# Up-projections of the feed-forward stages that read their moving columns in short runs from two halves

## The chip, the core and the metric

The kernel runs on one core of a Trainium2 chip. The metric is the device time of one execution in microseconds (us). A run is one execution that is timed by itself; the profile is one more execution, recorded instruction by instruction.

## The reference

The reference runs two blocks on one sequence of 256 tokens of width 1024, in fp32. What the change touches are the five feed-forward layers: four gated ones (inner width 2816) and one with a squared ReLU (inner width 4096).

```python
def swiglu(h, w_gu, w_down):
    g, u = jnp.split(h @ w_gu, 2, axis=-1)
    return (jax.nn.silu(g) * u) @ w_down

# first block, for each of two layers
x = x + 0.5 * swiglu(rms_norm(x, ln_ffn1[i]), ffn1_w_gu[i], ffn1_w_down[i])
... a mixer (even or odd) ...
x = x + 0.5 * swiglu(rms_norm(x, ln_ffn2[i]), ffn2_w_gu[i], ffn2_w_down[i])
... a gated addition ...
# second block, one layer: a mixer, and then
h2 = rms_norm_2(x, norm2_g[l])
x = x + jnp.square(jax.nn.relu(h2 @ mlp_w1[l])) @ mlp_w2[l]
```

## The kernel before

**Stages.** The program goes through ten stages in the order ffn0, even, ffn1, ple0, ffn2, odd, ffn3, ple1, second, mlp. The feed-forward stages are ffn0 to ffn3 and mlp. Activations are held transposed: 128 partitions are a slice of 128 of the 1024 channels, and the 256 tokens are the columns. Order on each engine is the order in which its program is written; nothing schedules it afterwards.

**Two halves of every number.** All weights come in units of 128 partitions x 1024 columns (512 KB). SP streams them into a ring of three buffers `raw`. ScalarE (ACT) rounds a unit to fp32r as `w_hi` (line 456), VectorE (DVE) takes what is left of it as `w_lo` (line 464). The normed activations lie in the same form: `h[:, k, 0, :]` is the rounded part of channel slice k and `h[:, k, 1, :]` its remainder, 256 columns each and next to each other. Two such buffers exist, `h` (ffn0, ffn2) and `h_of_feed_forward`, in the code `h_two` (ffn1, ffn3, mlp).

**An up-projection unit** is `up_product` (line 496). For each of the eight channel slices it issues a pair of matmuls into one PSUM bank: `w_lo` against the 256 columns of the rounded part, accumulated in columns 0 to 255, and `w_hi` against all 512 columns (rounded part and remainder), accumulated in columns 0 to 511. The first operand of a matmul is held in the array, the second one, the moving operand, is streamed through it column by column. ACT then copies the upper 256 columns of the bank (line 896) and DVE adds them to the lower 256 (line 911).

**A turn of a gated stage** works on 128 of the 2816 inner channels: two up-projection units (gate and up, 16 pairs), then one down-projection unit of 24 matmuls of 256 columns (`a_hi` and `a_lo` moving). A turn of mlp has one up-projection unit (8 pairs) and one down-projection of 12 matmuls of 512 columns (weights moving). The first inner channels of a stage (two units in each stage) are computed by `opening`, with matmuls of 256 columns, and not by `up_product`. So `up_product` is called for 42 units in each gated stage and for 30 in mlp.

**Short runs elsewhere.** One other place reads moving columns in short runs: the triangular solver of the stage second. Its `products(l, p_)` (line 2503) streams 32 plain fp32 columns that `earlier` (line 3302) picks in runs of 2, 4, 8 or 16 with gaps of the same length, level by level; `corrections` (line 2511) streams 32 columns that lie next to each other. Both work on 64x64 parts of the array, four of them side by side, and write PSUM without gaps.

All matmuls are issued through the helper `mm` (line 475), so that nearly all of them carry that line in the profile; they are told apart by the names of their operands and their shapes.

Of the kernel before, what the change touches and what calls it, by code (L numbers as in the profile page):

```python
# [11 lines left out]
T, P, D = 256, 128, 1024  # L12
KT = D // P
NB = T // P
UNIT = 8 * P
RING = 3
# [17 lines left out]


EARLY = ("odd", "even")
EVEN_ORDER = "q0 q1 q2 z0 q3 k0 k1 z1 k2 k3 z2 v0 v1 v2 z3 v3".split()

PARAMS = [("ln_ffn1_0", 8), ("ln_mix_0", 8), ("ln_ffn2_0", 8), ("ln_ple_0", 8),
# [122 lines left out]
def as_unit(m):  # L162

    u = np.zeros((P, UNIT), m.dtype)
    k = m.shape[0] // P
    u[:, :k * P] = m.reshape(k, P, P).transpose(1, 0, 2).reshape(P, k * P)
    return u
# [10 lines left out]
def placed(w, parts):  # L178

    out = np.zeros((w.shape[0], P), w.dtype)  # L180
    for at, first, n in parts:
        out[:, at:at + n] = w[:, first:first + n]
    return out


def col_units(w, first, n):
    return [as_unit(w[:, first + i * P:first + (i + 1) * P]) for i in range(n)]
# [17 lines left out]
def stage_units(name, a):  # L205
# [9 lines left out]
    if name == "even":  # L215
# [3 lines left out]
        out.append(as_unit(placed(w, [(0, ab, 4), (32, ab + 4, 4), (64, 640, 32)])))  # L219
        for s in EVEN_ORDER:  # L220
            out += col_units(w, 672 + (4 * "qkvz".index(s[0]) + int(s[1])) * P, 1)
# [65 lines left out]
def build(nc, a_x, a_p, a_w, a_par, a_con, a_gain, out, stages=STAGES):  # L287
# [11 lines left out]
    with ctx:  # L299
# [6 lines left out]
        def sbr(name, shape):  # L306

            return ctx.enter_context(nc.sbuf_tensor(name, shape, mybir.dt.float32r))
# [9 lines left out]
        w_hi, w_lo = sbr("w_hi", [P, RING, UNIT]), sbr("w_lo", [P, RING, UNIT])  # L318
# [8 lines left out]
        ps = ctx.enter_context(nc.psum_tensor("ps", [P, 8, 512], f32))  # L327
# [73 lines left out]
        order = {s: n for n, s in enumerate(stages)}  # L401
        late = [s[:3] in ("ffn", "ple", "mlp") or s in EARLY for s in stages]
        own_norm = [s in ("even", "second") for s in stages]
# [16 lines left out]
        def sems_of(stage):  # L420
            return sem(stage + "_tensor_steps"), sem(stage + "_scalar_steps"), sem(stage + "_vector_steps")
# [3 lines left out]
        class Links:  # L425


            n = 0
# [11 lines left out]
        def nth(u, i=None):  # L440

            return u + 1 if i is None else i * TURN + (u + 1)
# [31 lines left out]
        def mm(o, lhsT, rhs, start=True, stop=True):  # L474
            return TE.matmul(o, lhsT, rhs, start=start, stop=stop, skip_group_check=True)  # L475
# [12 lines left out]
        def after_mixer(n):  # L488

            return 0 < n < len(stages) and late[n] and stages[n - 1] in ("even", "odd", "second")  # L490

        def h_of(n):

            return h_two if after_mixer(n) or stages[n] in ("even", "second") else h

        def up_product(pe, u, bank, n, i=None):

            h_ = h_of(n)

            pe.wait_ge(s_lo, nth(u, i))  # L500
            for k in range(KT):
                c_ = slice(k * P, k * P + P)
                mm(ps[:, bank, 0:T], w_lo[:, u % RING, c_], h_[:, k, 0, :], k == 0, False)
                last = mm(ps[:, bank, :], w_hi[:, u % RING, c_], h_[:, k, :, :].rearrange("p a t -> p (a t)"), False, k == KT - 1)
            last.then_inc(s_prod, 1)

        def linear(pe, u, o, i=None, norm=None, normed=None, src=None):
# [305 lines left out]
        def ffn_pe(pe, f_):  # L813
# [55 lines left out]
            def body(j, i):  # L869
                if j == 0:  # L870
                    return first_units()
                if j >= f_.bufs:
                    pe.wait_ge(s_act, count(f_, j - f_.bufs, i))
                for half in range(f_.per - 1):
                    if f_.gated or j > 1:
                        if f_.gated and j == 1 and half == 1:
                            pe.wait_ge(s_sd, f_.norm + 1)
                        up_product(pe, f_.up(j) + half, f_.bank(j) + half, f_.norm, i=i)
                if f_.gated:
                    down(j - 1, i)  # L880
                elif j == f_.n - 1:
                    down(j - 2, i)
                    last_tokens_down()
                elif j < f_.n - 2:
                    down(j - 1, i)
# [162 lines left out]
        def even_mixer():  # L1048
# [44 lines left out]
            eps_, scale = rms[:, 1:2], MLA_QK ** -0.5  # L1093
            conv_of = {6 + i: int(s[1]) + 4 * "qkv".index(s[0]) for i, s in enumerate(EVEN_ORDER) if s[0] != "z"}
            z_of = {6 + i: int(s[1]) for i, s in enumerate(EVEN_ORDER) if s[0] == "z"}
            tensor_done, scalar_done, vector_done = sems_of("even")
# [2369 lines left out]
```

## Time and profile before

| | before |
|---|---|
| time, median of 2 runs | 1746.88 us (1743.96 to 1749.81) |
| span of the profiled execution | 1751.1 us |
| TensorE matmul (PE) busy | 1694.5 us, 97% of the span |
| TensorE weight load (PEld) busy | 1574.0 us, 90% |
| VectorE (DVE) busy | 1290.8 us, 74% |
| ScalarE (ACT) busy | 995.2 us, 57% |
| read from memory | 274.59 MB, 158 GB/s over the span |

The profiled execution gives its span alone, from its first instruction to its last; it lies 4.2 us (0.24%) above the median of the two timed runs. Matmuls are pipelined: a record's own length overlaps the next record, so what a matmul costs in a dense stretch is read from the distance between starts, not from its length.

### The profile page before, as it was taken

How to read it: one execution, taken by the hardware profiler on the slowest of the kernel's cores; microseconds unless marked ns; L12 is line 12 of the kernel's file. 1: busy time of each engine (PE TensorE's matmuls, PEld its weight loads, DVE VectorE, ACT ScalarE, POOL GpSimd, SP SyncE). 2: the span in 40 equal slices, each digit the busy share in tenths (PEclk: the TensorE clock that was granted, in tenths of full speed). 3: DMA queues.
4: the chain of work that ended last, by engine and by line, in shares of the span. 5: the costliest groups of instructions: out<-in, count | busy, mean ns of one | idle time of the engine just before them, and what ended most of it. 6: DMA issues, size and time to landing. Idle time of an engine off the chain costs nothing.

```text
span 1751.1 us, 37772 instructions
## 1 busy us (share of the span) xinstructions
PE 1694.5 (97%) x14502; PEld 1574.0 (90%) x14502; DVE 1290.8 (74%) x2137; ACT 995.2 (57%) x1562; POOL 3.0 (0%) x9
## 2 busy tenths in 40 slices
PE   7999999999999999999999999989999999899998
PEld 6999899889999989999988999989999998798887
DVE  6777867658777887777767777877788774567776
ACT  5544655445444664445555554668877875444444
POOL 0000000000000000000000000000000000000000
PEclk9999989899999999999999999999999999999999
DMA  6555533115555445554425655545555550055554
GB/s 230 191 188 183 165 133 109 62 31 181 192 191 188 162 166 192 180 191 157 145 82 173 192 188 188 169 157 184 178 183 191 175 163 4 23 174 179 186 187 144
DMA packets 75864, 278.24 MB, mean 159 GB/s; under 512 B 8432, under 2 KB 8688, under 8 KB 75248
## 3 DMA queue, kind: packets, MB, share of 16 engines
q1 hardware_dynamic: 75168, 273.58, 47.9%
q0 software_dynamic: 592, 3.15, 0.5%
q8 instruction: 81, 1.33, 0.3%
q14 instruction: 23, 0.19, 0.0%
HBM read 274.59 MB, written 2.10 MB: 158 GB/s over the span
## 4 chain that ended last, share of the span: by engine, by line
PE 83%; DVE 8%; ACT 6%; issue 2%; DMA 0%; DVEq 0%; SPq 0%; ACTq 0%
PE ps L475 82%; DVE w_lo L464 2%; ACT w_hi L456 2%; PE ps L2471 1%; DVE rstd L607 1%; DVE x L943 1%; DVE h L568 1%; DVE arena L911 0%; DVE arena L915 0%; ACT L2796 0%; ACT L2780 0%; DMA x<-x_t 0%; DVE arena L656 0%; DVE a_lo L931 0%; ACT arena L2133 0%
## 5 line engine op out<-in xcount | busy, mean ns | idle before, releaser
L475 PE MATMUL ps<-h,w_hi 128*128 128x256 f32 (+1 forms) x3380 | 732.4, 307 | 0.0
L464 DVE TENSOR_TENSOR w_lo<-raw,w_hi 128x1024 fp32r<-128x1024 f32 x514 | 621.4, 1215 | 86.6 <-ACT w_hi L456 67.5
L456 ACT ACTIVATE w_hi<-raw 128x1024 fp32r<-128x1024 f32 x514 | 538.6, 1050 | 223.2 <-PE ps L475 205.6
L475 PE MATMUL ps<-h,w_lo 128*128 128x256 f32 x2026 | 583.9, 289 | 22.9 <-DVE w_lo L464 15.6
L475 PEld LDWEIGHTS ps<-h,w_hi 128*128 128x128 f32 x3380 | 554.4, 193 | 26.4
L475 PEld LDWEIGHTS ps<-h,w_lo 128*128 128x128 f32 x2026 | 390.5, 193 | 30.1 <-DVE w_lo L464 14.5
L475 PE MATMUL ps<-h_of_feed_forward,w_hi 128*128 128x512 f32 (+1 forms) x1088 | 351.5, 374 | 0.0
L475 PE MATMUL ps<-h_of_feed_forward,w_lo 128*128 128x256 f32 x1000 | 278.8, 281 | 0.8 <-issue 0.6
L896 ACT ACTIVATE arena<-ps 128x256 f32<-128x256 f32 x208 | 79.1, 382 | 267.7 <-PE ps L475 267.7
L475 PEld LDWEIGHTS ps<-h_of_feed_forward,w_hi 128*128 128x128 f32 x1088 | 198.3, 188 | 36.3
L475 PE MATMUL ps<-a_hi,w_lo 128*128 128x256 f32 x776 | 218.3, 281 | 4.2 <-DVE a_lo L931 4.2
L475 PE MATMUL ps<-a_lo,w_hi 128*128 128x256 f32 x776 | 217.3, 280 | 0.0
L475 PE MATMUL ps<-a_hi,w_hi 128*128 128x256 f32 x776 | 217.0, 280 | 0.0
L911 DVE TENSOR_TENSOR arena<-ps,arena 128x256 f32<-128x256 f32 x208 | 88.3, 424 | 142.3 <-ACT arena L896 141.8
L475 PEld LDWEIGHTS ps<-h_of_feed_forward,w_lo 128*128 128x128 f32 x1000 | 188.2, 188 | 3.3 <-ACT h_of_feed_forward L560 1.2
L475 PEld LDWEIGHTS ps<-a_hi,w_lo 128*128 128x128 f32 x776 | 146.0, 188 | 6.0 <-DVE a_lo L931 5.5
L475 PEld LDWEIGHTS ps<-a_lo,w_hi 128*128 128x128 f32 x776 | 146.1, 188 | 3.2
L475 PEld LDWEIGHTS ps<-a_hi,w_hi 128*128 128x128 f32 x776 | 146.0, 188 | 0.0
L475 PE MATMUL ps<-arena 64*64 64x64 f32 (+6 forms) x2808 | 112.5, 241 | 9.3 <-issue 6.7
L475 PEld LDWEIGHTS ps<-arena 64*64 64x64 f32 (+3 forms) x2808 | 100.0, 147 | 21.3 <-issue 12.5
L915 DVE TENSOR_TENSOR arena<-arena,rstd 128x256 f32<-128x256 f32 x176 | 75.1, 427 | 6.0
L901 ACT ACTIVATE arena<-arena 128x256 f32<-128x256 f32 x120 | 50.1, 418 | 46.2 <-DVE arena L917 33.3
(354 smaller groups left out, 1447.9 us busy)
## 6 DMA issues: line engine op xcount, KB each, us to landing
raw<-weights SPq DMA_DIRECT2D x514, 512.0 KB, 3.4
con<-shape_constants SPq DMA_DIRECT2D x1, 1618.0 KB, 10.5
x<-x_t SPq DMA_DIRECT2D x1, 1024.0 KB, 5.0
stored<-x POOLq DMA_DIRECT2D x1, 1024.0 KB, 4.8
x<-stored POOLq DMA_DIRECT2D x1, 1024.0 KB, 7.9
out_t<-arena SPq DMA_DIRECT2D x4, 256.0 KB, 2.1
arena<-p_t POOLq DMA_DIRECT2D x2, 256.0 KB, 4.1
arena<-final_gain POOLq DMA_DIRECT2D x1, 512.0 KB, 4.6
```

The source lines that it names most:

```text
L456: A.activation(w_hi[:, u % RING, 0:n], raw[:, u % RING, 0:n], ACT.Copy).then_inc(s_hi, 1)
L464: V.tensor_tensor(w_lo[:, u % RING, 0:n], raw[:, u % RING, 0:n], f(w_hi[:, u % RING, 0:n]), SUB)\
L475: return TE.matmul(o, lhsT, rhs, start=start, stop=stop, skip_group_check=True)
L568: last = V.scalar_tensor_tensor(h_[:, k, 1, :], x[:, k, :], G(NORM_OF[stages[n]], k), f(h_[:, k, 0, :]), MUL, SUB)
L607: V.reciprocal(rstd[:, :], rstd[:, :]).then_inc(s_vc, vc.step())
L896: A.activation(rest[:, half, j % f_.bufs, :], ps[:, f_.bank(j) + half, T:2 * T], ACT.Copy).then_inc(s_rest, 1)
L901: A.activation(sg[:, j % f_.bufs, :], tg[:, j % f_.bufs, :], ACT.Silu if f_.gated else ACT.Square).then_inc(s_nl, 1)
L911: V.tensor_tensor((t_, u_)[half], ps[:, f_.bank(j) + half, 0:T], rest[:, half, j % f_.bufs, :], ADD)\
L915: V.tensor_tensor((t_, u_)[half], (t_, u_)[half], rstd[:, :], MUL).then_inc((s_scl, s_fac)[half], 1)
L943: V.scalar_tensor_tensor(x[:, pair_of(b), :], ps[:, b, :].rearrange("p (a t) -> p a t", a=2), 0.5, x[:, pair_of(b), :], MUL, ADD).then_inc ...
L2471: last = TE.transpose(ps[:, bk, s * P:s * P + P], two_heads(src, c, s), ident)
```

## The change

`up_product` gets a table of run lengths by stage, and a helper `taken` that reorders the columns of an operand. `taken` cuts the columns into two halves (`b=2`) and each half into runs of `w` columns; a run of the first half is followed by the run at the same place of the second half, then the next run of the first half, and so on. The same reordering is applied to the moving operand and to the PSUM columns that the matmul writes, so each product lands where it did before. In the matmul of 256 columns the halves are columns 0 to 127 and 128 to 255 of the rounded part; in the matmul of 512 columns they are the rounded part and the remainder. The runs are 4 columns in ffn0, 16 in ffn1, 8 in ffn2, 32 in ffn3 and 2 in mlp, each column four bytes in a partition.

```diff
+RUN_OF = {"ffn0": 4, "ffn1": 16, "ffn2": 8, "ffn3": 32, "mlp": 2}
...
         def up_product(pe, u, bank, n, i=None):
             h_ = h_of(n)
+            run = RUN_OF[stages[n]]
+
+            def taken(ap):
+
+                return ap.rearrange("p (b a w) -> p a b w", b=2, w=run)

             pe.wait_ge(s_lo, nth(u, i))
             for k in range(KT):
                 c_ = slice(k * P, k * P + P)
-                mm(ps[:, bank, 0:T], w_lo[:, u % RING, c_], h_[:, k, 0, :], k == 0, False)
-                last = mm(ps[:, bank, :], w_hi[:, u % RING, c_], h_[:, k, :, :].rearrange("p a t -> p (a t)"), False, k == KT - 1)
+                mm(taken(ps[:, bank, 0:T]), w_lo[:, u % RING, c_], taken(h_[:, k, 0, :]), k == 0, False)
+                last = mm(taken(ps[:, bank, :]), w_hi[:, u % RING, c_], taken(h_[:, k, :, :].rearrange("p a t -> p (a t)")),
+                          False, k == KT - 1)
             last.then_inc(s_prod, 1)
```

No instruction is added, removed or moved; every engine has as many rows as before. The TensorE rows at the end of an up-projection unit of ffn0 and the start of the down-projection behind it stood so before (`ps` is PSUM; behind the arrow are the operands, then the shape of what is written):

```order
L475 MATMUL ps<-h,w_lo 128x256
L475 MATMUL ps<-h,w_hi 128x512
L475 MATMUL ps<-a_hi,w_lo 128x256
L475 MATMUL ps<-a_lo,w_hi 128x256
L475 MATMUL ps<-a_hi,w_hi 128x256
```

They now stand so:

```order
L476 MATMUL ps<-h,w_lo 128x32x2x4
L476 MATMUL ps<-h,w_hi 128x64x2x4
L476 MATMUL ps<-a_hi,w_lo 128x256
L476 MATMUL ps<-a_lo,w_hi 128x256
L476 MATMUL ps<-a_hi,w_hi 128x256
```

The pair is in its old place with its old number of columns, but 256 columns are 32 times two runs of 4, and 512 columns are 64 times two runs of 4; the down-projection is untouched. In mlp the same place, the end of an up-projection unit and the down-projection behind it, now reads:

```order
L476 MATMUL ps<-h_of_feed_forward,w_lo 128x64x2x2
L476 MATMUL ps<-h_of_feed_forward,w_hi 128x128x2x2
L846 ISA
L848 REGISTER_ALU
L476 MATMUL ps<-w_hi,a_lo 128x512
L476 MATMUL ps<-w_lo,a_hi 128x512
L476 MATMUL ps<-w_hi,a_hi 128x512
```

There the runs are of 2 columns, and again only the pair's shape differs from before.

## Rows read from the trace of the kernel before

**Rows 1.** The page: busy time by engine, and the chain's shares by engine.

```profile
PE 1694.5 (97%) x14502; PEld 1574.0 (90%) x14502; DVE 1290.8 (74%) x2137; ACT 995.2 (57%) x1562; POOL 3.0 (0%) x9
...
PE 83%; DVE 8%; ACT 6%; issue 2%; DMA 0%; DVEq 0%; SPq 0%; ACTq 0%
```

**Rows 2.** Windows inside ffn0, ffn1, ffn2, ffn3 and mlp; PEclk is the granted clock.

```profile
24.00:190.00 166.00, 165.08 (x1109) 151.86 (x1108) 129.21 (x205) 83.40 (x122) 0.00 (x0) 1.00 0.58 185
412.00:580.00 168.00, 167.08 (x1121) 153.63 (x1120) 131.04 (x208) 83.38 (x122) 0.00 (x0) 1.00 0.57 185
635.00:803.00 168.00, 167.08 (x1120) 153.62 (x1119) 131.03 (x208) 83.36 (x122) 0.00 (x0) 1.00 0.57 185
936.00:1104.00 168.00, 166.54 (x1117) 153.16 (x1116) 131.03 (x208) 83.38 (x122) 0.00 (x0) 1.00 0.58 185
1577.00:1734.00 157.00, 157.00 (x789) 132.28 (x788) 110.95 (x169) 78.80 (x112) 0.00 (x0) 1.00 0.58 185
```

**Rows 3.** Groups by line and shape: the 512-column matmuls of the up-projections, all stages.

```profile
L475 PE MATMUL ps<-h_of_feed_forward,w_hi 128*128 128x512 f32 x912 | 319.9, 392 | 0.0
...
L475 PE MATMUL ps<-h,w_hi 128*128 128x512 f32 x672 | 235.1, 392 | 0.0
```

**Rows 4.** Timeline of PE in ffn0: start, length, instruction; down-projection, then 16 pairs.

```profile
102.44 0.28 PE L475 MATMUL ps<-a_hi,w_lo 128*128 128x256 f32 x1
...
105.25 0.28 PE L475 MATMUL ps<-h,w_lo 128*128 128x256 f32 x1
105.36 0.39 PE L475 MATMUL ps<-h,w_hi 128*128 128x512 f32 x1
105.59 0.28 PE L475 MATMUL ps<-h,w_lo 128*128 128x256 f32 x1
...
110.79 0.28 PE L475 MATMUL ps<-a_hi,w_lo 128*128 128x256 f32 x1
```

**Rows 5.** Timeline of PE in mlp: eight pairs, then the down-projection.

```profile
1602.53 0.28 PE L475 MATMUL ps<-h_of_feed_forward,w_lo 128*128 128x256 f32 x1
1602.65 0.40 PE L475 MATMUL ps<-h_of_feed_forward,w_hi 128*128 128x512 f32 x1
...
1605.32 0.40 PE L475 MATMUL ps<-w_hi,a_lo 128*128 128x512 f32 x1
```

**Rows 6.** Timeline of PE, a norm's column sums in plain fp32, eight records.

```profile
1123.03 1.89 PE L475 MATMUL ps<-arena,con 128*128 128x256 f32 x8
```

**Rows 7.** Groups by line and shape: the plain fp32 matmuls of 256 columns.

```profile
L475 PE MATMUL ps<-arena,con 128*128 128x256 f32 x96 | 23.7, 382 | 2.3 <-ACT arena L668 1.5 <-DVE arena L602 0.8
```

**Rows 8.** Timeline of PE in stage second: moving columns in runs of 2, then contiguous.

```profile
1450.43 1.14 PE L475 MATMUL ps<-x,arena 64*64 64x32 f32 x64
1451.39 2.44 PE L475 MATMUL ps<-arena 64*64 64x32 f32 x122
...
1460.30 1.13 PE L475 MATMUL ps<-arena 64*64 64x32 f32 x64
1461.25 0.69 PE L475 MATMUL ps<-x,arena 64*64 64x32 f32 x33
```

## The prediction

> **What bounds the kernel now.** I read the page first. PE, the matmul side of TensorE, is busy 97% of the span of 1751.1 us, and the chain of waits lies on it for 83% [rows 1]. Then the windows inside the five feed-forward stages: there PE is busy for 165.08 of 166 us, 167.08 of 168 and so on, at a granted clock of 1.00, which is the upper of TensorE's two levels, 2.4 GHz. DVE is busy 129 to 131 us of those windows (111 of 157 in mlp), ACT some 80, the DMA engines 57 to 58% [rows 2]. So in exactly the stages that the change touches TensorE is the only bound, without a gap that could hide anything: whatever a changed matmul gains or loses goes into the time one to one. In the other direction nothing is late next, since DVE, ACT and the weight stream have over a fifth of each window free.
>
> What the columns cost today is read from starts. In ffn0, 16 pairs begin at 105.25 and the next instruction at 110.79 [rows 4]: 5.54 us, 346 ns a pair. In mlp eight pairs run from 1602.53 to 1605.32 [rows 5]: 2.79 us, 349 ns. A pair is 768 columns; at 2.4 GHz with a column a cycle that would be 320 ns, so 26 to 29 ns a pair are not explained by the column count. The down-projection in front, 24 matmuls of 256 contiguous columns, takes 105.25 - 102.44 = 2.81 us, 117 ns each against 107 for 256 columns at 2.4 GHz [rows 4]: the same small excess.
>
> **The change part by part.** Instructions, waits, semaphores, transfers and the place of each result stay; DVE and ACT read the same bank in the same layout. The one thing that changes is the order in which a pair's 768 columns are read from the buffer and written to PSUM. The pairs are 672 in `h` and 912 in `h_of_feed_forward` [rows 3], that is 336 in each of four gated stages and 240 in mlp. They take 1344 x 346 ns + 240 x 349 ns = 465 + 84 = 549 us, 31% of the span. The question is what one pair costs afterwards, by run length.
>
> No row shows a short run at the rate of one column a cycle, so the cost is bounded from both sides.
>
> Lower end: the excess goes altogether and a pair takes its 320 ns. That is 1344 x 26 + 240 x 29 = 41.9 us less. Nothing in the rows says that the excess comes from the order of columns; the same excess stands on the down-projection, whose operand is another buffer.
>
> Upper end: a pair's columns come at half rate. The trace has matmuls that take two cycles a column, the plain fp32 ones: eight records of 256 columns span 1.89 us [rows 6], each is 382 ns long [rows 7], so starts are (1.89 - 0.38) / 7 = 0.216 us apart, 0.843 ns a column. A pair of 768 columns would take 648 ns, 302 more in the gated stages and 299 more in mlp. Were it all five stages, 1344 x 302 + 240 x 299 = 406 + 72 = 478 us.
>
> In between, the nearest row for a short run is the solver. Its first group that streams 32 columns in runs of 2 starts at 1450.43 and the contiguous group behind it at 1451.39: 64 records in 0.96 us. A contiguous group takes the same, from 1460.30 to 1461.25, 0.95 us [rows 8]. The switch between runs thus shows no price. The row is a soft bound, though: four parts of the array work side by side, each gets a record every 60 ns, and 32 columns at two cycles need only 27 ns of it, so up to 33 ns in 16 runs, 2 ns a run, could hide. The solver also writes PSUM without gaps, so that side of the change is shown by no row at all.
>
> I take zero. The row nearest in kind (a moving operand in runs of 2, read by the same engine) shows none. The shortest run is a pair of neighbouring 4-byte columns, and at no run length does the operand fall to single columns. Nothing else is added that could take time. The sum is 549 us of pairs before and 549 after.
>
> A rule speaks against this. The Trainium skill, "PSUM — Partial Sum Buffer", section Specifications, puts it flatly: any access that is not contiguous slows matmuls significantly. "Advanced Engine Details and Errata", section Memory Cachelines, softens the same rule to every two consecutive elements being contiguous, which all five run lengths satisfy. By the flat form every stage is slower, by the soft form none; no run here shows either for PSUM, so the flat form stands beside a rival below.
>
> **The rivals.**
>
> *A loss at every switch of runs (slower).* If the reader of the moving operand or the writer of PSUM loses one column time at each jump, 0.417 ns at 2.4 GHz, the price goes by the number of runs, 768 / w in a pair. That is 336 x 192 = 64,512 runs in ffn0, 16,128 in ffn1, 32,256 in ffn2, 8,064 in ffn3, and 240 x 384 = 92,160 in mlp; 213,120 in all, 88.8 us, 1836 us. If today's excess is already such a loss of one column in 16 (48 x 0.417 = 20 of the 26 ns), only runs below 16 add to it: 20.2 in ffn0, 6.7 in ffn2, 33.6 in mlp, 60.5 us, 1807 us. For it speaks that an excess proportional to the columns exists at all; against it the solver's equal groups, as far as they reach. It decides from 0.16 ns a run, 35 us. Chance 0.18.
>
> *Only the runs of 2 are too short (slower).* If the path needs more than two neighbouring columns to keep its rate, mlp alone falls, at worst to two cycles a column: 240 x 299 ns = 72 us, 1819 us. The solver's runs of 2 speak against it only for reads at two cycles a column, which is just the rate that this rival would leave. It decides from half of that loss. Chance 0.15.
>
> *All non-contiguous runs are slow alike (slower).* By the upper end above, 478 us, 2225 us. This is what the flat rule of "PSUM — Partial Sum Buffer" would make of it. Chance 0.05.
>
> *The alternation removes the excess (faster).* 42 us less, 1705 us. It needs nearly the whole excess, in all stages, to come from the order of columns. Chance 0.04.
>
> That the change does nothing is excluded as far as the order of rows shows: the pairs stand there with shapes like 128x64x2x4 in place of 128x512.
>
> **How the numbers follow.** The forecast, no cost, has the remaining chance, 0.58. A difference of zero is set on the median of the timed runs, 1746.9 us; the profiled execution's own span of 1751.1 is 0.24% above it and serves only for the pieces. Predicted: 1747 us. In its own case the time should lie between 1738 and 1756, half a per cent either way, somewhat more than the two runs' spread of 1743.96 to 1749.81. For 8 in 10 the range has to reach into the slower rivals: up to 1820 it takes in the runs of 2 wholly and the loss per switch for a good half, which with the forecast makes about 0.83; the case of all runs alike, the dearest part of the loss per switch and the gain are left out. A change under 2%, 35 us, is what I count as none; a loss per switch below 0.16 ns belongs there, some 0.03 of that rival. So: faster 0.04, the same 0.61, slower 0.35.
>
> **What would show it.** Right: distances between starts of 346 to 349 ns a pair in all five stages, whatever the run length, and unchanged window rows. A loss per switch shows as pair distances that grow as 1/w: longest in mlp, then ffn0, ffn2, ffn1, ffn3, by 160, 80, 40, 20 and 10 ns at one column time. The runs of 2 alone show as mlp pairs of up to 648 ns, with the four gated stages as before. All runs alike shows as all five stages stretched by the same factor. A gain would show pairs near 320 ns. Wrong altogether would be a PE idle time in these stages, or a clock below 1.00 there.

## The result and the profile after

The changed kernel takes 1806.97 us (median of 2 runs, 1806.30 to 1807.64) against 1746.88 before: a ratio of 1.0345, 95% interval 1.0322 to 1.0369, 60 us slower. The time lies in the stated range (1738 to 1820), but the likeliest case, no cost, did not happen. The profiled execution has a span of 1805.8 us and a time of 1807.64. Its span is only 54.7 us longer than the one profiled before, because that one spent 6.6 us more in stages that the change does not touch (by the starts in the two traces).

The page first, the lines that answer to [rows 1].

```profile
PE 1749.3 (97%) x14502; PEld 1589.1 (88%) x14502; DVE 1290.3 (71%) x2137; ACT 996.3 (55%) x1562; POOL 3.0 (0%) x9
...
PE 87%; DVE 8%; ACT 4%; issue 1%; DMA 0%; SPq 0%; DVEq 0%; ACTq 0%
```

Every count is as before, DVE and ACT are as busy as before to within 1.1 us, and PE has 54.8 us more. The matmuls have become longer; no other engine has more to do. The windows inside ffn0, ffn1, ffn2, ffn3 and mlp, which answer to [rows 2], say the same.

```profile
24.00:196.00 172.00, 171.57 (x1095) 152.04 (x1094) 127.41 (x203) 81.92 (x119) 0.00 (x0) 1.00 0.54 177
417.00:588.00 171.00, 170.28 (x1115) 154.70 (x1114) 129.88 (x207) 83.38 (x122) 0.00 (x0) 1.00 0.57 181
644.00:818.00 174.00, 172.72 (x1117) 155.43 (x1116) 130.93 (x208) 83.42 (x122) 0.00 (x0) 1.00 0.56 179
951.00:1122.00 171.00, 169.69 (x1116) 153.86 (x1115) 130.75 (x208) 83.36 (x122) 0.00 (x0) 1.00 0.56 181
1594.00:1788.00 194.00, 194.00 (x795) 146.91 (x794) 111.20 (x170) 79.67 (x113) 0.00 (x0) 1.00 0.47 151
```

PE is full, the granted clock is 1.00, and mlp needs 194 us for some 795 matmuls where 157 us held 789. The groups of the 512-column matmuls, against [rows 3]:

```profile
L476 PE MATMUL ps<-h_of_feed_forward,w_hi 128*128 128x512 f32 x912 | 363.6, 429 | 0.0
L476 PE MATMUL ps<-h,w_hi 128*128 128x512 f32 x672 | 250.5, 411 | 0.0
```

Both groups are longer (392 ns before), the one that holds mlp more. A group mixes stages, so the price is read from starts. PE's timeline in ffn0 (runs of 4), the first two pairs of a turn and the instruction behind its 16th pair, against [rows 4]:

```profile
108.27 0.28 PE L476 MATMUL ps<-h,w_lo 128*128 128x256 f32 x1
108.39 0.42 PE L476 MATMUL ps<-h,w_hi 128*128 128x512 f32 x1
108.64 0.29 PE L476 MATMUL ps<-h,w_lo 128*128 128x256 f32 x1
...
114.24 0.28 PE L476 MATMUL ps<-a_hi,w_lo 128*128 128x256 f32 x1
```

5.97 us for 16 pairs, 373 ns each where 346 stood. In mlp (runs of 2), eight pairs, against [rows 5]:

```profile
1653.13 0.33 PE L476 MATMUL ps<-h_of_feed_forward,w_lo 128*128 128x256 f32 x1
1653.29 0.51 PE L476 MATMUL ps<-h_of_feed_forward,w_hi 128*128 128x512 f32 x1
1653.63 0.34 PE L476 MATMUL ps<-h_of_feed_forward,w_lo 128*128 128x256 f32 x1
...
1657.17 0.40 PE L476 MATMUL ps<-w_hi,a_lo 128*128 128x512 f32 x1
```

4.04 us, 505 ns a pair where 349 stood. Over whole stages, medians of the distances between starts, in ns. A pair is the sum of its two medians, and the last column gives the time from the first to the last pair of the stage, before and after:

| stage, run | 256 columns | 512 columns | pair | before | first to last, us |
|---|---|---|---|---|---|
| ffn3, 32 | 119 | 238 | 357 | 346 | 174.2 to 177.6 |
| ffn1, 16 | 120 | 240 | 360 | 346 | 173.7 to 178.0 |
| ffn2, 8 | 125 | 242 | 367 | 346 | 173.7 to 180.6 |
| ffn0, 4 | 121 | 253 | 374 | 346 | 173.7 to 182.6 |
| mlp, 2 | 170 | 336 | 506 | 348 | 161.6 to 199.3 |

The stages grow by 3.4, 4.3, 6.9, 8.9 and 37.7 us, 61.2 in all; the timed runs differ by 60.1. So there are two things to explain: a large price of the runs of 2, and a small one in the gated stages, 23.5 us together.

### The profile page after: what moved, and what is told of

Read it like the earlier page. It is cut to its first block, busy times and chain, and to the rows that moved or that the text cites. A ratio compares the mean times of both kernels' runs of the same rounds, so it can differ in the third digit from the quotient of the medians.

```text
span 1805.8 us, 37772 instructions
## 1 busy us (share of the span) xinstructions
PE 1749.3 (97%) x14502; PEld 1589.1 (88%) x14502; DVE 1290.3 (71%) x2137; ACT 996.3 (55%) x1562; POOL 3.0 (0%) x9
## 4 chain that ended last, share of the span: by engine, by line
PE 87%; DVE 8%; ACT 4%; issue 1%; DMA 0%; SPq 0%; DVEq 0%; ACTq 0%
PE ps L476 85%; DVE w_lo L465 2%; ACT w_hi L457 1%; PE ps L2478 1%; DVE rstd L614 1%; DVE x L950 1%; DVE h L575 1%; DVE arena L918 0%; DVE arena L922 0%; DMA x<-x_t 0%; DVE arena L663 0%; ACT h L567 0%; DVE a_lo L938 0%; ACT arena L2140 0%; ACT arena L589 0%
## 5 line engine op out<-in xcount | busy, mean ns | idle before, releaser
L476 PE MATMUL ps<-h,w_hi 128*128 128x256 f32 (+1 forms) x3380 | 745.5, 310 | 0.0
L476 PE MATMUL ps<-h_of_feed_forward,w_hi 128*128 128x512 f32 (+1 forms) x1088 | 395.1, 405 | 0.0
L476 PE MATMUL ps<-h_of_feed_forward,w_lo 128*128 128x256 f32 x1000 | 294.9, 297 | 0.7 <-issue 0.6
```

## The experiments

Below, "512" is the median distance from the start of a 512-column matmul of an up-projection to the next start; "256" likewise. Contiguous they are 229.5 and 117. Every kernel here was timed once, `mlp_only` four times. The kernel before, timed beside them, took 1741.52 us (once, beside the first eight kernels) and 1746.43 (median of seven, beside the other four). Totals are therefore good to some 5 us, and the readings go by the distances.

**Read or write? `read_only` and `write_only`.** The reordering is taken off one of the two operands.

```diff
 read_only
-  mm(taken(ps[:, bank, 0:T]), ..., taken(h_[:, k, 0, :]), ...)
+  mm(ps[:, bank, 0:T], ..., taken(h_[:, k, 0, :]), ...)
 write_only
+  mm(taken(ps[:, bank, 0:T]), ..., h_[:, k, 0, :], ...)
 (the 512-column matmul likewise)
```

> Only the moving operand is taken in runs (4, 16, 8, 32, 2 by stage as in the change); PSUM is written column after column again, so that the sums of different tokens are mixed and only the time counts. Theory R (the read of the moving operand from SBUF sets the price): pairs stay at 374, 360, 367, 357 and 506 ns by stage as in the change, time near 1807 us. Theory W (the write to PSUM sets it): pairs fall back to 346 to 348 ns in all stages, time near 1747 us. If both share it, the gated stages and mlp come out between.

> Only the PSUM columns are written in runs; the moving operand is read column after column again (the sums of different tokens are mixed, only the time counts). Theory W: pairs of 374, 360, 367, 357 and 506 ns as in the change, near 1807 us. Theory R: 346 to 348 ns everywhere, near 1747 us.

`read_only` took 1807.13 us with pairs of 374, 360, 367, 357 and 500 ns. `write_only` took 1746.71 us with pairs of 347 and 348. Its timeline in mlp, where PSUM is written in runs of 2:

```profile
1652.17 0.28 PE L476 MATMUL ps<-h_of_feed_forward,w_lo 128*128 128x256 f32 x1
1652.30 0.40 PE L476 MATMUL ps<-h_of_feed_forward,w_hi 128*128 128x512 f32 x1
...
1654.96 0.40 PE L476 MATMUL ps<-w_hi,a_lo 128*128 128x512 f32 x1
```

Eight pairs in 2.79 us, exactly as in [rows 5]. The price is one of reading; writing PSUM in runs of 2 to 32 adds nothing that the distances show. The 500 ns in mlp, where the change has 506, are no share of the write: in `places` below, mlp runs the change's own order and takes 500 too. The flat form of the rule in the Trainium skill's "PSUM — Partial Sum Buffer", Specifications, does not hold for these writes: 229.5 ns contiguous, 230 in runs of 2.

**Run length or stage? `sweep2`, `mlp_only`.** The runs are dealt out anew.

```diff
 sweep2
-RUN_OF = {"ffn0": 4, "ffn1": 16, "ffn2": 8, "ffn3": 32, "mlp": 2}
+RUN_OF = {"ffn0": 2, "ffn1": 8, "ffn2": 32, "ffn3": 128, "mlp": 4}
 mlp_only
+RUN_OF = {"ffn0": 128, "ffn1": 128, "ffn2": 128, "ffn3": 128, "mlp": 2}
```

> The change with the runs dealt out anew: 2 in ffn0, 8 in ffn1, 32 in ffn2, 128 in ffn3, 4 in mlp. If the run length alone sets the pair: 506 ns in ffn0, 367 in ffn1, 357 in ffn2, near 346 to 350 in ffn3 and 376 in mlp, and the time is 1747 + 336 x (160 + 21 + 11 + 2) ns + 240 x 28 ns = 1819 us. If the buffer or the stage sets it (mlp is slow for another reason than its run of 2): ffn0 stays near 374 ns and mlp near 506 ns, about 1800 us.

> The change's run of 2 stays in mlp; the gated stages get runs of 128, which leaves their 256-column matmuls contiguous and cuts the 512-column ones into four runs. If the price of the run of 2 is the part that matters: gated pairs of 346 to 348 ns, mlp pairs of 506, 1747 + 240 x 158 ns = 1785 us, a ratio of 1.022. If the loss goes by the number of runs in all stages: about 1747 + 38 us in mlp as well, but the four gated stages would still show some 2 to 3 ns a pair more. If the stages interact (a late mlp hides behind something): less than 1775 us.

`sweep2` took 1813.82 us, against 1819 foretold by run length alone: pairs of 494 ns in ffn0, 367, 357, 347 and 380 in mlp. The price goes with the run, not with the stage or the buffer, to within some 12 ns a pair. `mlp_only` took 1782.71 us, a ratio of 1.0201 (1.0178 to 1.0225), 36 us where 38 were foretold, with gated pairs of 347 and mlp pairs of 506. It is clearly slower than the kernel before, by just about 2%. The runs of 2 in mlp are three fifths of the whole loss, and they add up with the rest.

**The hop or the line? `near`, `near_8b`.** `near` takes first all even runs of an operand, then all odd ones, so that the address moves on by 2w columns and does not hop between halves. `near_8b` is `near` with the buffer `h` moved by 8 bytes.

```diff
 near
-return ap.rearrange("p (b a w) -> p a b w", b=2, w=run)
+return ap.rearrange("p (a b w) -> p b a w", b=2, w=run)
 near_8b, in addition
-h = sbr("h", [P, KT, 2, T])
+h = sbr("h", [P, KT * 2 * T + 8])[:, 2:2 + KT * 2 * T].rearrange(...)
```

> Same run lengths by stage, but all even runs are taken first and then all odd ones: from one run to the next the address advances by 2w columns and never hops between the two halves but once. Theory S (short runs cost, wherever the next one lies): pairs as in the change, 374, 360, 367, 357 and 506 ns, near 1807 us. Theory H (the hop between two places 512 or 1024 bytes apart costs): pairs of 346 to 350 ns, near 1747 us.

> The order of the kernel near (even runs first, then odd ones, which took 233 ns for 512 columns in runs of 4 and of 8, and 453 in runs of 2), with the buffer h moved by 8 bytes, so that each run in ffn0 (4 columns, 16 bytes) lies across a boundary of 16 bytes; ffn1, ffn3 and mlp use the other buffer and are the control. Theory L (the read pays for every 16-byte line that it enters, 453 / 256 = 1.77 ns): runs of 4 enter two lines each, 256 in all, and take some 453 ns in ffn0; runs of 8 in ffn2 enter three lines for two, 340 ns; time about 1831 + 336 x (0.33 + 0.16) = 1996 us with the 256-column matmuls counted too. Theory J (the read pays for the jump or the short run itself): 233 ns as before, 1831 us.

`near` took 1831.38 us, which neither theory gave: 512 is 233 ns in runs of 4 and of 8, 235 in runs of 16, 240 in runs of 32, and 453 in runs of 2. Without the hop, runs of 4 cost almost nothing, and runs of 2 cost more than in the change. One 512-column matmul of its mlp, runs of 2, and the next start, 0.45 us later:

```profile
1650.65 0.64 PE L476 MATMUL ps<-h_of_feed_forward,w_hi 128*128 128x512 f32 x1
1651.10 0.41 PE L476 MATMUL ps<-h_of_feed_forward,w_lo 128*128 128x256 f32 x1
```

Its ffn0, runs of 4:

```profile
104.44 0.28 PE L476 MATMUL ps<-h,w_lo 128*128 128x256 f32 x1
104.56 0.40 PE L476 MATMUL ps<-h,w_hi 128*128 128x512 f32 x1
104.79 0.28 PE L476 MATMUL ps<-h,w_lo 128*128 128x256 f32 x1
...
110.05 0.28 PE L476 MATMUL ps<-a_hi,w_lo 128*128 128x256 f32 x1
```

And the same runs of 4, in the same order, 8 bytes further, in `near_8b`:

```profile
101.68 0.39 PE L476 MATMUL ps<-h,w_lo 128*128 128x256 f32 x1
101.89 0.63 PE L476 MATMUL ps<-h,w_hi 128*128 128x512 f32 x1
102.34 0.41 PE L476 MATMUL ps<-h,w_lo 128*128 128x256 f32 x1
...
112.59 0.30 PE L476 MATMUL ps<-a_hi,w_lo 128*128 128x256 f32 x1
```

16 pairs go from 5.61 to 10.91 us, 512 from 233 to 453 ns. ffn2 (runs of 8, now three pieces instead of two) goes to 330 against 340 foretold, the stages in the other buffer stay where they were, and the time is 1995.76 us against 1996 foretold. Number and length of the runs are the same in both kernels; only where they lie against multiples of 16 bytes differs. So the read pays for each 16-byte line, four fp32 columns, that it enters; with two columns read from each of 256 lines that is 453 / 256 = 1.77 ns a line. A run of 2 from a line of its own uses half of what it paid for.

**What of a line entered twice? `hop2`, `again`, `places`.** In the change the two runs of 2 of a line come one hop apart, and 336 ns lie between 453 and 229.5. `hop2` reads runs of 2 alternately from two stretches that begin 256, 260, 264, 272 or 288 columns apart; `again` reads the same few columns over and over; `places` takes runs of 2 in turn from more than two stretches (in mlp from two, as in the change).

```diff
 hop2 (and hop4, with runs of 4)
+two = flat[:, at:at + 2 * apart].rearrange("p (b d) -> p b d", b=2)[:, :, 0:T]
+return two.rearrange("p b (a w) -> p a b w", w=run)     # at = k % 7 * 512
 again
+return flat[:, at:at + few].unsqueeze(1).to_broadcast([P, 512 // few, few])     # at = k * 512
 places
+PLACES_OF = {"ffn0": 4, "ffn1": 8, "ffn2": 16, "ffn3": 32, "mlp": 2}
+return ap.rearrange("p (b a w) -> p a b w", b=places, w=2)
```

> The same with runs of 2. The two runs of a 16-byte line are read with one run of the other stretch between them. Theory L, with a line paid at every entry: 453 ns in all stages; with the last two lines kept: some 230 to 252. The change's own 333 lies between. Theory B: the time depends on the distance (256, 260, 264, 272, 288 columns by stage).

> Only the read of the 512-column matmul changes: it takes the same few columns over and over (4 in ffn0, 16 in ffn1, 2 in ffn2, 64 in ffn3, 256 in mlp; the products are not the reference's, only the time counts). 512 columns at 2.4 GHz are 213 ns, today's contiguous read takes 229.5. If the 16 ns are the price of fetching lines and a line stays at hand: 213 to 217 ns for 2 and 4 columns. If every column's step costs whatever it reads: 229.5 in all stages. If a line is fetched anew at each entry of a run (Theory L at its strictest): 2 columns over and over take 453 ns, 4 columns 230.

> Runs of 2 in all stages, taken in turn from 4 stretches of the operand in ffn0, 8 in ffn1, 16 in ffn2, 32 in ffn3 and 2 in mlp (as in the change); read and write are reordered alike. Each 16-byte line is entered twice, with 3, 7, 15, 31 or 1 runs of other stretches between. Theory K (a line entered anew costs 1.77 ns, a line still at hand only its two columns, 0.83 ns; only about two lines are kept): 512 columns take 128 x 1.77 + 128 x 0.83 = 333 ns in mlp and 256 x 1.77 = 453 ns in all the others. If many lines are kept: 333 ns up to that number, 453 behind it. Theory M (every entry of the alternating order costs the same 1.30 ns, nothing is kept): 333 ns in all five stages, about 1747 + 336 x 4 x 0.158 + 38 = 1997 us; by Theory K about 1747 + 336 x 4 x 0.33 + 38 = 2229 us.

`hop2` gave 341, 322, 322, 329 and 324 ns (1909.40 us): the distance matters little, and neither 453 nor 230 to 252 came, the two values that Theory L allowed. `again` (1742.78 us) gave 215 ns for 2 and for 4 columns over and over, 230 for 64 and for 256, and 243 for 16. A single line read over and over costs nothing but its columns. Its ffn0, 4 columns over and over:

```profile
103.67 0.28 PE L476 MATMUL ps<-h,w_lo 128*128 128x256 f32 x1
103.79 0.38 PE L476 MATMUL ps<-h,w_hi 128*128 128x512 f32 x1
104.01 0.28 PE L476 MATMUL ps<-h,w_lo 128*128 128x256 f32 x1
...
109.01 0.28 PE L476 MATMUL ps<-a_hi,w_lo 128*128 128x256 f32 x1
```

5.34 us for 16 pairs, 334 ns: 512 columns in 215 ns, where 2.4 GHz alone gives 213. The 16 ns of excess are gone there, and they are back with 64 columns, or 16 lines, in turn. So the excess of the contiguous read goes with its lines: 229.5 ns over 128 lines are 1.79 ns a line.

`places` asks how long a line is kept. By Theory K a line entered anew costs 1.77 ns and one still at hand its two columns, 0.83 ns; with two stretches that is 128 x 1.77 + 128 x 0.83 = 333 ns, with more stretches than lines kept 453. Measured: 331 with two stretches, 444 with four, 485 with eight, 442 and 443 with 16 and 32; 2230.32 us against 2229 foretold by K and 1997 by M. The trace with four stretches:

```profile
102.16 0.42 PE L476 MATMUL ps<-h,w_lo 128*128 128x256 f32 x1
102.39 0.64 PE L476 MATMUL ps<-h,w_hi 128*128 128x512 f32 x1
102.84 0.42 PE L476 MATMUL ps<-h,w_lo 128*128 128x256 f32 x1
```

Nothing is left of the half price: the read behaves as if it kept the last two or three lines, not four. Theory K also makes 333 ns of `hop2`, which took 322 to 341. The 485 ns with eight stretches are 7% above the model and stay unexplained.

**The rest in the gated stages: `hop4`, `phase`, `one_weight`.** Aligned runs of 4 and more enter no line twice, and still lose 8 to 24 ns when they alternate. `hop4` asks for the distance of the two stretches, `phase` for the place of a contiguous read and of the weights, `one_weight` for the weight load's own reads.

```diff
 phase: READ_OF = {"ffn0": (0, 8), "ffn1": (8, 0), "ffn2": (8, 8), "ffn3": (4, 0), "mlp": (2, 0)}
+return flat[:, at + of_h:at + of_h + 512]     # at = k % 7 * 512; the weights' slice k % 7 begins of_w columns later
 one_weight (runs 4, 128, 8, 32, 2)
-w_hi[:, u % RING, c_]
+w_hi[:, u % RING, k * P:k * P + 1].to_broadcast([P, P])     # w_lo likewise
```

> Only the 512-column matmul is reordered, and only its read: runs of 4 alternately from two stretches of 256 columns that begin 256 columns apart in ffn0 (as in the change), 260 in ffn1, 264 in ffn2, 272 in ffn3, 288 in mlp (other activations than the reference's are read, only the time counts). Theory B (the loss of the aligned runs, 252 ns for 229, comes of the two places lying 1024 bytes apart, on one bank): 252 ns in ffn0 and 230 or less in some of the others. Theory A (alternating costs by itself): 252 ns in all five. Contiguous 256-column matmuls stay at 117.

> Contiguous reads as before the change, but the 512-column matmul's read begins 0, 8, 8, 4 and 2 columns later in ffn0, ffn1, ffn2, ffn3 and mlp, and its weights are taken 8, 0, 8, 0 and 0 columns later (other values than the reference's, only the time counts). Asked is what the alternating runs of 4 and more lose beyond the lines they enter (8 to 23 ns of 230). Theory C (the reads of the moving operand meet the weight loads on the same part of SBUF, and the place of one against the other decides): 512 columns leave 229.5 ns in the stages where only one of the two is moved (ffn0, ffn1, ffn3) and keep it in ffn2. Theory N (the place doesn't matter): 229 to 231 ns everywhere; in mlp, where each line is entered once as before and one line is added, 231.

> Asked is the rest of the loss: 512 columns in aligned runs of 4, 8 and 32 take 252, 242 and 238 ns though they enter no line twice. The change with contiguous columns in ffn1 (runs of 128) and with the weight load of each pair reading one and the same column 128 times (the products are not the reference's, only the time counts). Theory C2 (the alternating read meets the weight loads' own reads of SBUF, which now stay on one line): 512 columns fall to 227 to 231 ns in ffn0, ffn2 and ffn3. Theory N2 (alternating costs by itself, whatever the weight load reads): 252, 242 and 238 ns as before, ffn1 at 229.5, mlp at 333. Time: some 1807 - 4 by N2 (ffn1 alone gains), some 1785 by C2.

`hop4` gave 245, 245, 245, 242 and 240 ns (1771.01 us), where its two theories had 252 throughout or a fall to 230. Alternating costs at every distance tried, so the 1024 bytes between the two places are not the cause. The contiguous 256-column matmuls beside it did not stay at 117 either, but took 117 to 124.

`phase` gave 234, 234, 235, 233 and 233 (1754.85 us). Neither Theory C nor Theory N foretold that: moving both does not give 229.5 back, and the place is not quite without a price. The 3 to 5 ns can't be put down to the move alone, since no stage of `phase` has both in their old place, and in all of them the eighth slice reads near the first one's columns again.

`one_weight` gave 248, 232, 243, 237 and 328 (1802.58 us): the loss stays although the weight load reads one column only. Each of these explanations fails. What is shown is that this part is a read too (`read_only`), that it mostly goes when the address only moves on (`near`: 233 for 253 in runs of 4, 233 for 242 in runs of 8, but 240 for 238 in runs of 32), and that 16 columns over and over show it as well (`again`, 243). Its cause is open.

No kernel tried that reads all of its own columns beats the one before: contiguous, as they were, they are read fastest.

## Why the prediction was right in its range and wrong in its case

**What bounds the kernel** held: PE stayed full at a clock of 1.00, no other engine appeared, and the stages with longer pairs grow by 61.2 us, against 60.1 between the timed runs. The range held because it had been stretched to reach two slower rivals; the forecast of no cost lies 60 us off.

**The step that failed is "I take zero".** It rested on the solver's runs of 2 [rows 8] as the nearest row. The prediction itself had worked out that up to 2 ns a run could hide there, and that a rival decides from 0.16 ns a run; so the row could not tell zero from a price that matters, and zero was taken all the same. In the up-projections a run of 2 costs (336 - 229.5) / 256 = 0.42 ns in the change and (453 - 229.5) / 256 = 0.87 ns in `near`. At that price the 16 runs of a solver record would take 7 to 14 ns, well inside the 33 ns that were free. Whether the solver pays it at all is not shown. Its columns also come at two cycles each, by the rate that the prediction took from [rows 6], so a run of 2 lasts 1.69 ns there, nearly the 1.77 ns of a line; either reason would hide the price, and no run separates them.

One reading of [rows 8] is wrong besides. The group that starts at 1451.39 is not contiguous: it begins with `neighbours` (line 2495), which streams every second column, single ones, and which the section on short runs leaves out. The length read off for the runs of 2 stands, and so does the contiguous group at 1460.30. The first 64 records from 1451.39 take 0.93 us, so even single columns show no price in that stage.

**The excess of 26 ns a pair** was seen and set aside as unexplained. It was the one row at full rate that told of the mechanism: a contiguous read already takes the time of its lines and not that of its columns (229.5 against 215 ns in `again`). A resource that is used to the full by the ordered stream has nothing to give to a disordered one.

**The rule and the row.** The soft rule of the Trainium skill's "Advanced Engine Details and Errata", section Memory Cachelines, has two sides, and the prediction used only the first. For PSUM, pairs of neighbouring elements, it agrees with `write_only` (230 ns). For SBUF it asks for at least two hits on a 16-byte line; here two hits a line read at half rate (`near`, 453 against 229.5 ns) and four at the full one; three were not run. The line of 16 bytes itself is what `near_8b` shows.

**The rivals.** "Only the runs of 2 are too short" had the place right and 37.7 of the 60 us; its bound of 72 us was twice too dear for the change, where by Theory K a line still at hand is not paid again (506 ns a pair, not 648). With the lines visited far apart in time the pair is even dearer than that bound: `near` has 680. "A loss at every switch" gave 1807 us in its second form, and the time is 1807, but by chance: it foretold 20.2 us in ffn0, 6.7 in ffn2, none in ffn1 and ffn3 and 33.6 in mlp, while the stages show 8.9, 6.9, 4.3, 3.4 and 37.7, and at constant number, length and order of runs the matmul's time doubles with their alignment (`near_8b`). Its sign came out, pairs longest in mlp, then ffn0, ffn2, ffn1 and ffn3, and its first form has the 158 ns a pair in mlp nearly right (160), but it puts 80 ns on ffn0, where 28 were measured. `near` settles it: as many runs of 4 as in the change, and 512 columns in 233 ns. "All runs alike" and the gain are excluded by the table of stages. A total that fits is no proof of a mechanism; the parts have to fit.

**The chances.** 0.61 on no change was too much: the bound on the slow side rested on a row with idle room in it, at another rate, and the write side on none.

## What to carry to other kernels

A moving operand in fp32r at 2.4 GHz should be read in whole, aligned lines of 16 bytes, four columns, and in order; a gap inside a line costs as much as the missing columns would. The order in which PSUM is written was free in the runs tried, 2 to 32 columns from two halves, so a permutation of columns belongs on the output side. When a price is to be bounded from a row, the row must run as densely and at the same rate, not only show the same shape: what could hide in its idle room is part of the bound.

## What the hardware showed beside that

Entering a 16-byte line costs TensorE's moving read 1.77 ns (256 lines in 453 ns), against 1.67 ns for its four columns at 2.4 GHz, so fp32r reads at best 2.23 columns a ns from fresh lines (512 in 229.5) and 2.38 from a line at hand (215). In the alternating order the price of the second visit is low with two stretches and full with four (331 and 444 ns). In `phase`, where the contiguous read or the weights begin 2 to 8 columns further on, 512 columns take 233 to 235 ns instead of 229.5; what part of that is the move is not shown.
